# Second layer's experts of a hybrid trunk: plain fp32 products on two column halves of the array, 64 places per expert

## The chip, the cores and the metric

The kernel runs on one core of one Trainium2 chip. The metric is the time of one execution on the device in microseconds (us). TensorE's clock has two levels, 1.2 and 2.4 GHz; the profile gives the granted clock of a stretch as a share, 0.50 and 1.00.

## The reference

Two layers share one trunk. The second layer updates only the 256 latent tokens. Each layer ends with a mixture of 16 experts; every token goes to two experts of one group. Everything is fp32.

```python
def hier_moe(t, rg_w, rg_b, re_w, re_b, w1, w3, w2):
    ...
    out = jnp.zeros_like(t)
    for e in range(N_EXPERTS):
        h = jax.nn.silu(t @ w1[e]) * (t @ w3[e])
        out = out + combine[:, e:e + 1] * (h @ w2[e])
    return out
```

`w1[e]` and `w3[e]` are 1024 x 512, `w2[e]` is 512 x 1024: 2.097 MB each, 6.29 MB per expert and 100.7 MB in a layer. In the second layer the 256 tokens make 512 token-expert pairs. Worked out from the reference's own inputs, its experts get 37, 50, 39, 40, 25, 30, 26, 21, 32, 32, 20, 32, 39, 32, 38 and 19 of them.

## The kernel before

Everything ahead of the experts is done in stages; the change leaves those alone. In a layer's expert part each expert has a fixed number of **places** (`CAP`): 112 in the first layer and 96 in the second. A branch (`overflow`) handles an expert that gets more tokens than places; 50 is the most in layer two, so it isn't taken.

Tokens lie in DRAM as rows (`xrows`). For each expert GpSimd gathers its rows into the tile `XROW` with an indirect DMA (`gather_tokens`), whose row numbers come from a table read into `IDX`. TensorE transposes them (L2357) into the banks `XT`. The products are H1 = rows x W1 and H3 = rows x W3; silu(H1) x H3 is formed by ScalarE and VectorE (tile `GM`), transposed by TensorE (L2367, bank `GT`), and multiplied by W2 into the banks `Y`. ScalarE copies Y into `YROW`, and GpSimd scatters that to `yrows` in DRAM (`store_outputs`). After all experts the two rows of each token are gathered back, combined and written out.

**How a product is made before.** fp32 accuracy comes from splitting: each operand is a high part rounded to fp32r and a low part, the rest. ScalarE rounds a chunk of 1024 weight columns (L1314, `high`), VectorE subtracts (L1932, `low`), and TensorE adds three fp32r products per pair of operands (`three`, L2023): high x high, low x high, high x low. A chunk goes through `parts_r` (or `rows_r`) in one of four buffers; `PER` = 4 chunks make a weight. One expert takes 72 matmuls of 512 columns (24 for each weight), with the tokens as the stationary operand.

**The weights' way in.** SyncE loads whole weights (2.097 MB, L830) into a ring of three slots (`SLOTS`), in the order W1(e), W3(e), W2(e-1). It issues the load that reuses a slot when VectorE has split the last chunk of the weight that was there (`chunk_low`). The first three (W1(0), W3(0), W1(1)) are issued long before the experts start.

**Order on TensorE.** Per expert e: the first chunk of W1(e), the transposes of `GM`(e-1), the other chunks of W1(e), W3(e), W2(e-1), with the transposes of the gathered rows of e+1 after W2(e-1)'s first chunk. The experts 2 to 14 are a hardware loop (`Fori`).

The conditioning stage (`adaptive`, L2126) plays a part below: it makes plain fp32 products with a stationary operand of 32 columns, which `tile_position=(0, c0)` puts at column 0, 32, 64 or 96 of the array, eight per weight.

Of the kernel before, what the change touches and what calls it, by code (L numbers as in the profile page):

```python
# [32 lines left out]
P = 128  # L33
# [37 lines left out]
def tiles_of(l):  # L71
    return TT if l < LAYERS - 1 else 2
# [43 lines left out]
AHEAD, AHEAD_GATES = 3, 4  # L116
CAP = (112, 96)
PARTS_COLS = 2 * ((KD + FE) * max(CAP) + (BUFS - 1) * WIDTH) + CHUNK
# [22 lines left out]
def plan_fills():  # L141
# [19 lines left out]
    for l in range(LAYERS):  # L161
# [99 lines left out]
        add((l, "H1"), (0,), NEXP, False)  # L261
        add((l, "H3"), (1,), NEXP, False)
        add((l, "GT"), (2,), NEXP)
        for half in range(2):
            add((l, "XT", half), (3 + half,), NEXP)
            add((l, "Y", half), (5 + half,), NEXP, False)
    return at
# [60 lines left out]
def build(nc, x, c, ctx_in, c_ctx, ada_w, ada_b, norm1_g, norm2_g, w_in, qk_g, hy_short_w, hy_short_b, hy_f_w1,  # L328
# [11 lines left out]
    with ExitStack() as stack:  # L340
# [3 lines left out]
        def sem(name):  # L344
            return stack.enter_context(nc.semaphore(name))
# [126 lines left out]
        BACK = [R1[:, i * D:(i + 1) * D] for i in range(4)] + [R3[:, (4 + i) * D:(5 + i) * D] for i in range(4)]  # L472
        GM = TMP[:, 1, :]
        ADA_ROWS = TMP[:, 2:4, :]

# [64 lines left out]
        rows_loaded = sem("rows_loaded")  # L540
        y_stored = sem("y_stored")
        back_loaded = [sem(f"back_loaded{i}") for i in range(ROWS_OUT)]
        ht_high = sem("ht_high")
# [212 lines left out]
        def _(sp):  # L756
# [35 lines left out]
            for l in range(LAYERS):  # L792
# [48 lines left out]
                with sp.Fori(1, NEXP - 1) as e:  # L841

                    sp.wait_ge(chunk_low, e * (3 * PER) + (CHUNKS * l - 2 * PER))
                    load_expert("W3", e)
                    sp.wait_ge(chunk_low, e * (3 * PER) + (CHUNKS * l - PER))
                    load_expert("W2", e - 1)
                    sp.wait_ge(chunk_low, e * (3 * PER) + CHUNKS * l)
                    load_expert("W1", e + 1)
                for what, e in (("W3", NEXP - 1), ("W2", NEXP - 2), ("W2", NEXP - 1)):
                    wait_split(sp, loads[load_no[(l, what, e)] - SLOTS][0])  # L850
                    load_expert(what, e)

                sp.wait_ge(flag_ready, l + 1)
                over = sp.value_load(FLAG[0:1, 0:1], min_val=0, max_val=1)
                with sp.If(over > 0):
                    sp.wait_ge(chunk_used, CHUNKS * (l + 1))
                    for j, what in enumerate(("W1", "W3", "W2")):
                        kk = FE if what == "W2" else KD
                        sp.dma_start(ring[:, j, :].rearrange("p (k n) -> p k n", k=kk), expert_source(l, what, 0)) \
                            .then_inc(over_loaded[l][j], 16)  # L860
                    with sp.Fori(1, NEXP) as e:
                        for j, what in enumerate(("W1", "W3", "W2")):
                            b, n, per = over_bank(("Y", T - 1, 1) if what == "W2" else ("H3", FE - 1), T)
                            sp.wait_ge(over_full[l][b], e * per + (n + 1 - per))
                            kk = FE if what == "W2" else KD
                            sp.dma_start(ring[:, j, :].rearrange("p (k n) -> p k n", k=kk),
                                         expert_source(l, what, e)).then_inc(over_loaded[l][j], 16)
                    for key in (("H3", FE - 1), ("Y", T - 1, 1)):
                        b, n, per = over_bank(key, T)
                        sp.wait_ge(over_full[l][b], NEXP * per)  # L870
# [7 lines left out]
        def _(pool):  # L878
# [56 lines left out]
            def store_outputs(l, e):  # L935

                wait_read_e(pool, (l, "Y", 1), e)
                C = CAP[l]
# [21 lines left out]
            for l in range(LAYERS):  # L960
# [15 lines left out]
                for i in range(len(chunks)):  # L976
# [14 lines left out]
                pool.wait_ge(table_written, 16 * 2 * tile_no(l, T))  # L991
                pool.dma_start(IDX[0:CAP[l], :, :], table[l][0:NEXP * CAP[l], :].rearrange("(c e) a -> c e a", e=NEXP)) \
                    .then_inc(index_loaded, 16)
                pool.wait_ge(index_loaded, 16 * (l + 1))
                pool.wait_ge(tok_stored, 16 * tile_no(l, T))
                gather_tokens(l, 0)
                for e in range(1, NEXP):
                    wait_full_e(pool, (l, "XT", 1), e - 1)
# [5 lines left out]
                pool.wait_ge(y_stored, 16 * NEXP * (l + 1))  # L1004
                for t in range(T):
# [9 lines left out]
        def _(act):  # L1015
# [44 lines left out]
            for l in range(LAYERS):  # L1060
# [303 lines left out]

                for p in range(2 * PER):
                    high(0, p)
                    if p == BUFS - 1:
                        round_rows(0)
                    if p == 2 * PER - 2:
                        gate_act(0)  # L1370
                expert(1)
                with act.Fori(2, NEXP - 1) as e:
                    expert(e)
                expert(NEXP - 1)
                for p in range(PER):
                    high(NEXP, p)
                    if p == PER - 2:
                        round_gated(NEXP - 1)
                        copy_outputs(NEXP - 1)
                copy_outputs(NEXP)  # L1380
                act.wait_ge(flag_ready, l + 1)
# [15 lines left out]
        def _(dve):  # L1397
# [147 lines left out]
            for l in range(LAYERS):  # L1545
# [156 lines left out]
                if l == 0:  # L1702
                    dve.wait_ge(rest_loaded, 16 * REST)
                    for m in range(LAYERS):
                        for j in range(2):
                            link(nc.vector.tensor_copy(TOKI[:, m, j, :, 0], TOKF[:, 0, :]))
                            link(ts(TOKI[:, m, j, :, 1], TOKF[:, 0, :], float(P * tiles_of(m) * j), None, ALU.add))
                    link(ts(TOKF[:, 0, :], TOKF[:, 0, :], float(SPILL), None, ALU.add))
# [260 lines left out]

                for p in range(2 * PER):  # L1970
                    low(0, p)
                    if p == BUFS - 1:
                        rows_low(0)
                expert(1)
                with dve.Fori(2, NEXP - 1) as e:
                    expert(e)
                expert(NEXP - 1)
                for p in range(PER):
                    low(NEXP, p)
                    if p == PER - 2:  # L1980
                        gated_low(NEXP - 1)

# [7 lines left out]
        def _(pe):  # L1990
# [152 lines left out]
            for l in range(LAYERS):  # L2143
# [265 lines left out]

                row_transposes(0)  # L2410
                for p in range(2 * PER):
                    chunk(0, p)
                row_transposes(1)
                expert(1)
                with pe.Fori(2, NEXP - 1) as e:
                    expert(e)
                expert(NEXP - 1)
                gated_transposes(NEXP - 1)
                for p in range(PER):
                    chunk(NEXP, p)  # L2420

# [94 lines left out]
```

## Time and profile before

| what | us |
|---|---|
| median of 3 runs | 1871.95 |
| lowest and highest of them | 1864.04, 1872.09 |
| the profiled execution | 1863.37 |
| its span, first to last instruction | 1861.6 |
| layer two's experts, first transposes to last product | 1542.1 to 1837.3 |

Times in a profile are microseconds from the span's start. PE is TensorE (PEld its loads of the stationary operand), DVE VectorE, ACT ScalarE, POOL GpSimd, SPq SyncE's DMA queue. The trace records a plain fp32 matmul as two matmuls, and an fp32r matmul and a transpose as one: `x16` at L2126 is eight matmuls. In DMA views q1 carries the weights and other plain transfers, q0 the indirect ones, and the last figure of each is the time that its packets took, as a share of 16 DMA engines' time.

### The profile page before, as it was taken

What the parts mean: (1) busy time and instruction counts of PE and PEld (TensorE: products, weight loads), DVE (VectorE), ACT (ScalarE), POOL (GpSimd) and SP (SyncE); (2) the same over time, 40 slices, a digit from 0 to 9 for tenths busy, and PEclk for the clock granted to TensorE, in tenths of its full rate; (3) what the DMA queues carried; (4) which work ended last, traced back from release to release, by engine and by line L of the source; (5) the groups of instructions that cost most, each with busy time, mean ns of one, the idle gap of its engine ahead of it and who ended that gap; (6) DMA issues with size and microseconds to landing.
All of it is one profiled execution on the core that took longest, in us unless ns stands there. A gap on an engine that the chain in (4) does not pass through costs nothing.

```text
span 1861.6 us, 24114 instructions
## 1 busy us (share of the span) xinstructions
PE 1607.9 (86%) x8241; PEld 1234.2 (66%) x8241; DVE 1126.1 (60%) x1610; ACT 911.7 (49%) x1430; POOL 465.2 (25%) x413
## 2 busy tenths in 40 slices
PE   4969888999999998689999947779799948999994
PEld 1447675776888876467777725667599836777772
DVE  1562524787133244278889867547727456989885
ACT  0322242452333332368888834344355426888882
POOL 0045631000424250101110136640056711111111
PEclk8879998999999999799999979889999968999997
DMA  9952121000132247969999983130034425999993
GB/s 328 364 148 91 46 90 46 1 1 1 46 136 91 74 178 262 377 236 377 382 378 374 379 280 119 46 136 1 1 120 165 169 101 209 374 356 368 363 364 121
DMA packets 88366, 358.21 MB, mean 192 GB/s; under 512 B 9363, under 2 KB 13956, under 8 KB 75732
## 3 DMA queue, kind: packets, MB, share of 16 engines
q1 hardware_dynamic: 76364, 334.41, 48.1%
q0 software_dynamic: 11184, 22.58, 3.9%
q8 instruction: 53, 0.87, 0.2%
q14 instruction: 37, 0.30, 0.1%
q10 hardware_dynamic: 728, 0.05, 0.0%
HBM read 352.51 MB, written 19.18 MB: 200 GB/s over the span
## 4 chain that ended last, share of the span: by engine, by line
PE 43%; DVE 7%; DMA 5%; POOL 2%; issue 2%; ACT 2%; SPq 0%; DVEq 0%; POOLq 0%; ACTq 0%
PE bank L2023 36%; PE bank L1996 3%; PE bank L2357 1%; DMA ring<-in_exp_w 1%; DMA xrows<-R 1%; DMA yrows<-R,IDX 1%; PE bank L2367 1%; DVE HT L1418 1%; DVE R L1736 1%; POOL HS L957 1%; DVE NMX L1725 1%; PE bank L2197 1%; POOL parts_r L982 1%; DMA R<-yrows,GIDX 1%; PE bank L2126 1%
## 5 line engine op out<-in xcount | busy, mean ns | idle before, releaser
L2023 PE MATMUL bank<-parts_r 128*112 128x512 f32 (+3 forms) x2244 | 545.5, 387 | 8.2 <-ACT R L1348 3.5
L2023 PEld LDWEIGHTS bank<-parts_r 128*112 128x112 f32 (+2 forms) x2244 | 374.0, 175 | 124.9 <-issue 5.3
L1932 DVE TENSOR_TENSOR parts_r<-ring,parts_r 128x1024 fp32r<-128x1024 f32 x288 | 342.3, 1221 | 32.0 <-ACT parts_r L1314 27.0
L982 POOL TENSOR_TENSOR parts_r<-ring,parts_r 128x512 fp32r<-128x512 f32 x145 | 201.4, 1389 | 517.6 <-ACT parts_r L1117 509.2
L1314 ACT CAST parts_r<-ring 128x1024 fp32r<-128x1024 f32 x288 | 299.8, 1054 | 45.1 <-PE bank L2023 37.4
L2023 PE MATMUL bank<-rows_r,parts_r 128*112 128x512 f32 (+2 forms) x764 | 202.6, 367 | 0.0
L2023 PE MATMUL bank<-HT_r,parts_r 128*128 128x512 f32 (+1 forms) x752 | 187.9, 341 | 4.6 <-POOL parts_r L982 3.6
L1117 ACT CAST parts_r<-ring 128x512 fp32r<-128x512 f32 x185 | 114.9, 621 | 131.6 <-PE bank L2023 128.1
L2023 PEld LDWEIGHTS bank<-rows_r,parts_r 128*112 128x112 f32 (+2 forms) x764 | 133.5, 175 | 37.1 <-DVE rows_r L1932 0.3
L1932 DVE TENSOR_TENSOR rows_r<-ring,rows_r 128x1024 fp32r<-128x1024 f32 x96 | 117.4, 1223 | 48.2 <-ACT rows_r L1314 48.2
L2023 PEld LDWEIGHTS bank<-HT_r,parts_r 128*128 128x128 f32 x752 | 130.3, 192 | 22.4 <-POOL parts_r L982 6.6
L930 POOL DMA_INDIRECT R<-xrows,IDX x32 | 32.1, 1002 | 362.4 <-PE bank L2357 343.0
L1314 ACT CAST rows_r<-ring 128x1024 fp32r<-128x1024 f32 x96 | 100.7, 1049 | 9.3 <-PE bank L2023 9.2
L1996 PEld LDWEIGHTS bank<-R 128*128 128x128 f32 x640 | 76.0, 193 | 41.6 <-issue 22.6
L2023 PE MATMUL bank<-HT_r,R_r 128*128 128x512 f32 (+1 forms) x304 | 82.2, 362 | 16.5 <-DVE R L1699 8.3
L1996 PE MATMUL bank<-R 128*128 128x128 f32 x640 | 85.0, 284 | 12.4 <-DVE R L1736 12.3
L982 POOL TENSOR_TENSOR R_r<-ring,R_r 128x512 fp32r<-128x512 f32 x57 | 75.7, 1328 | 59.9 <-ACT R_r L1117 57.0
L2023 PE MATMUL bank<-parts_r,HT_r 128*128 128x512 f32 x168 | 61.3, 429 | 29.1 <-POOL parts_r L982 16.6
L1215 ACT ACTIVATE R<-bank,NMX 128x512 f32<-128x512 f32 (+1 forms) x96 | 59.2, 617 | 46.9 <-issue 18.7
L939 POOL DMA_INDIRECT yrows<-R,IDX x32 | 32.3, 1008 | 197.2 <-ACT R L1348 182.9
L1075 ACT COPY TMP<-bank 128x512 f32<-128x512 f32 x24 | 14.1, 586 | 133.1 <-PE bank L2126 119.8
L2126 PE MATMUL bank<-ring,CC 128*32 128x512 f32 x384 | 56.3, 712 | 23.5 <-DMA ring<-in_ada_w 20.7
(266 smaller groups left out, 2488.3 us busy)
## 6 DMA issues: line engine op xcount, KB each, us to landing
ring<-in_exp_w SPq DMA_DIRECT2D x96, 2048.0 KB, 10.0
ring<-in_ada_w SPq DMA_DIRECT2D x24, 2048.0 KB, 12.0
ring<-in_w_in SPq DMA_DIRECT2D x22, 2048.0 KB, 8.3
ring<-in_w_branch SPq DMA_DIRECT2D x6, 2048.0 KB, 7.7
ring<-in_w_out SPq DMA_DIRECT2D x4, 2048.0 KB, 7.8
ring<-in_w_in SPq DMA_DIRECT2D x4, 1024.0 KB, 8.8
xrows<-R SPq DMA_DIRECT2D x6, 512.0 KB, 13.5
X<-in_x SPq DMA_DIRECT2D x2, 1024.0 KB, 11.8
```

Of the source, the lines that this page charges most:

```text
L930: pool.indirect_dma_start(out=XROW[0:C, :], out_offset=None, in_=xrows[l][:, :], in_offset=bass.IndirectOffsetOnAxis(ap=IDX[0:C, e, 0:1], ...
L939: pool.indirect_dma_start(out=yrows[l][:, :], out_offset=bass.IndirectOffsetOnAxis(ap=IDX[0:C, e, 1:2], axis=0), in_=YROW[0:C, :], in_offs ...
L957: link(nc.gpsimd.tensor_tensor(HS[:, i % 2, 2, :], HS[:, i % 2, 1, :], HALF[:, 0:HEADS], ALU.pow), head_rstd, i + 1)
L982: link(nc.gpsimd.tensor_tensor(dst[:, 1, :], chunk_weights(l, i), dst[:, 0, :].bitcast(F32), ALU.subtract), gate_low, high_no(l, i) - vect ...
L1117: link(nc.scalar.copy(chunk_parts(l, i)[:, 0, :], chunk_weights(l, i)), gate_high, high_no(l, i) + 1)
L1215: read(nc.scalar.activation(PB[:, u % 3, 0:nk], bank(key)[:, 0:nk], ACT.Exp, bias=nm, accum_out=AT[:, g % 2, 1, h:h + 1]), key)
L1314: nc.scalar.copy(WP[b][:, 0, :], src).then_inc(chunk_high, 1)
L1418: ins = ts(HT[:, k, SEQ * s:SEQ * s + SEQ], bank(key)[:, SEQ * s:SEQ * s + SEQ], AM[:, norm, k, s:s + 1], MODS[l][:, (24 if norm else 0) + ...
L1932: tt(WP[b][:, 1, :], src, WP[b][:, 0, :].bitcast(F32), ALU.subtract).then_inc(chunk_low, 1)
L1996: ins = mm(dst, a, b, start=(i == 0), stop=(i == len(pairs) - 1))
L2023: ins = mm(dst, a[p], b[q], start=(first and i == 0), stop=(last and i == 2))
L2126: ins = mm(bank(key)[c0:c0 + 32, :], CC[:, k, :], w[:, k, :], start=(k < 4), stop=(k >= 4), tile_position=(0, c0))
```

## The change

Only the second layer's experts change.

- `CAP` goes from 96 to 64 places.
- No splitting: ScalarE and VectorE no longer make high and low parts, and TensorE multiplies the fp32 weights straight from the ring.
- `columns_hidden`: with 64 places the stationary operand has 64 columns. Two matmuls per k (8 of them), one on array columns 0 to 63 for weight columns 0 to 255, one on columns 64 to 127 for 256 to 511: 16 matmuls of 256 columns for W1 and for W3. H1 and H3 then fill 128 partitions x 256 columns.
- `columns_outputs`: the same for W2, 8 matmuls of 512 columns; Y is one bank, its lower half holding the first 512 output columns, its upper half the rest.
- `columns_gated`: `GM` is transposed by eight matmuls with 64 x 64 tiles against the identity.
- ScalarE copies XT, GT and Y (one bank instead of two), and takes silu of 256 columns; VectorE multiplies 256 columns.
- SyncE issues the load that reuses a slot when the product with the weight that was there is complete (`wait_product`), for every load after W1(1).
- GpSimd stores both halves of Y in one scatter of 128 rows of 512 elements. `IDX` is therefore loaded twice, into partitions 0 to 63 and 64 to 127, and VectorE adds one to the upper half's row numbers once.
- The hardware loops of layer two are written out.

```diff
-CAP = (112, 96)
+CAP = (112, 64)
+HALF_SLOTS = 64
...
+                if l:
+                    for n in range(load_no[(l, "W1", 1)] + 1, len(loads)):
+                        wait_product(loads[n - SLOTS][0])
+                        load_expert(*loads[n][0][1:])
...
+                for row in (0,) if l == 0 else (0, HALF_SLOTS):
+                    pool.dma_start(IDX[row:row + CAP[l], :, :],
+                                   table[l][0:NEXP * CAP[l], :].rearrange("(c e) a -> c e a", e=NEXP)) \
+                        .then_inc(index_loaded, 16)
...
+                def columns_hidden(what, e):
+
+                    key, load = (l, "H1" if what == "W1" else "H3"), (l, what, e)
+                    w = slot_kn(load)
+                    wait_slot(pe, load)
+                    wait_bank_e(pe, key, e)
+                    wait_read_e(pe, (l, "XT", e % 2), e // 2)
+                    for k in range(KD):
+                        for c in range(2):
+                            ins = mm(bank(key)[C * c:C * c + C, 0:256], XG[e % 2][:, k, :],
+                                     w[:, k, 256 * c:256 * c + 256], start=(k == 0), stop=(k == KD - 1),
+                                     tile_position=(0, C * c))
+                    full(ins, key)
+
+                def columns_gated(e):
+
+                    key = (l, "GT")
+                    wait_read_e(pe, (l, "H3"), e)
+                    wait_bank_e(pe, key, e)
+                    for i in range(FE):
+                        for c in range(2):
+                            rows = slice(C * c, C * c + C)
+                            ins = mm(bank(key)[rows, C * i:C * i + C], GM[rows, i:256:FE], ident[rows, rows],
+                                     start=True, stop=True, tile_position=(C * c, C * c))
+                    full(ins, key)
+
+                def columns_outputs(e):
+
+                    key, load = (l, "Y", e % 2), (l, "W2", e)
+                    w = slot(load).rearrange("p (k n) -> p k n", k=FE)
...
+                    for k in range(FE):
+                        for c in range(2):
+                            ins = mm(bank(key)[C * c:C * c + C, :], GTS[:, k, :], w[:, k, 512 * c:512 * c + 512],
+                                     start=(k == 0), stop=(k == FE - 1), tile_position=(0, C * c))
+                    full(ins, key)
...
+                    columns_rows(0)
+                    columns_hidden("W1", 0)
+                    columns_hidden("W3", 0)
+                    columns_rows(1)
+                    for e in range(1, NEXP):
+                        columns_hidden("W1", e)
+                        columns_gated(e - 1)
+                        columns_hidden("W3", e)
+                        columns_outputs(e - 1)
+                        if e + 1 < NEXP:
+                            columns_rows(e + 1)
+                    columns_gated(NEXP - 1)
+                    columns_outputs(NEXP - 1)
```

On TensorE, the last expert of layer two stood so before (`parts_r` and `rows_r` hold the split weights and tokens, `bank_free` tells that a result bank was read):

```order
L2023 MATMUL bank<-parts_r 96x512 [waits chunk_low,bank_free3,bank_free0]
L2023 MATMUL bank<-parts_r 96x512 x5
L2367 MATMUL bank<-ident,TMP 128x96 [waits bank_free2,bank_free1]
L2367 MATMUL bank<-ident,TMP 128x96 x3
L2023 MATMUL bank<-parts_r 96x512 [waits chunk_low]
L2023 MATMUL bank<-parts_r 96x512 x5
...
L2023 MATMUL bank<-parts_r 96x512 [waits bank_free6,chunk_low,bank_free5,bank_free2]
```

And so it stands for one expert now (`slot_loaded` tells that a weight has landed):

```order
L2522 MATMUL bank<-ring,R 64x256 [waits bank_free4,bank_free0,slot_loaded0]
L2522 MATMUL bank<-ring,R 64x256 x15
L2535 MATMUL bank<-ident,TMP 64x64 [waits bank_free2,bank_free1]
L2535 MATMUL bank<-ident,TMP 64x64 x7
L2522 MATMUL bank<-ring,R 64x256 [waits bank_free4,bank_free1,slot_loaded1]
L2522 MATMUL bank<-ring,R 64x256 x15
L2548 MATMUL bank<-ring,R 64x512 [waits bank_free5,bank_free2,slot_loaded2]
L2548 MATMUL bank<-ring,R 64x512 x7
L2510 MATMUL bank<-ident,R 128x64 [waits bank_free3,rows_loaded]
L2510 MATMUL bank<-ident,R 128x64 x7
```

The whole of W1, W3 and W2 now follow each other with one wait each, straight from the ring; the two transposes stand between them, and each is followed by a product that needs ScalarE's copy of some bank.

On SyncE, the loads of layer two and the stores of the token rows, before and then now (`bank_full0` is H1 complete, `bank_full1` H3, `bank_full5` and `bank_full6` Y):

```order
L830 DMA ring<-in_exp_w 128x4096 [waits gate_low] x3
L840 DMA xrows<-R 128x1024 [waits bank_free2,bank_free1]
L840 DMA xrows<-R 128x1024 [waits bank_free4,bank_free3]
L841 UNCONDITIONAL_BRANCH
L841 ISA
L830 ISA [waits chunk_low]
L830 DMA ring<-in_exp_w 128x4096
```

```order
L836 DMA ring<-in_exp_w 128x4096 [waits gate_low] x3
L846 DMA xrows<-R 128x1024 [waits bank_free2,bank_free1]
L846 DMA xrows<-R 128x1024 [waits bank_free4,bank_free3]
L836 DMA ring<-in_exp_w 128x4096 [waits bank_full0]
L836 DMA ring<-in_exp_w 128x4096 [waits bank_full1]
...
L836 DMA ring<-in_exp_w 128x4096 [waits bank_full5]
```

The first load that waits is W3(1): before it waited for the split of W1(0), now it waits for the product with W1(0).

## Rows read from the trace of the kernel before

**Rows 1.** The page's first line: the span.
```profile
span 1861.6 us, 24114 instructions
```

**Rows 2.** Chain of waits, two experts of layer two (start us, us, what).
```profile
1573.04 5.56 PE bank L2023 x24
1578.60 0.45 PE bank L2367 x4
1579.04 11.09 PE bank L2023 x48
1590.13 0.86 PE bank L2357 x8
```

**Rows 3.** Busy PE, PEld, DVE, ACT, POOL; clock, DMA share, GB/s: twelve experts of layer two.
```profile
1572.00:1788.00 216.00, 216.00 (x1014) 156.52 (x1013) 193.37 (x194) 179.21 (x216) 24.56 (x24) 1.00 0.97 365
```

**Rows 4.** DMA of the same twelve experts.
```profile
q1 hardware_dynamic: 5201, 75.78, 92.4%
q0 software_dynamic: 2688, 3.08, 4.3%
...
ring<-in_exp_w SPq DMA_DIRECT2D x36, 2048.0 KB, 9.9
```

**Rows 5.** DMA where loads wait only for DMA: conditioning weights, 30 to 75 us.
```profile
DMA packets 7962, 17.30 MB, mean 385 GB/s; under 512 B 157, under 2 KB 157, under 8 KB 7960
```

**Rows 6.** SyncE's issues of expert loads in layer two: first, second and last.
```profile
1529.89 0.35 SPq L830 DMA_DIRECT2D ring<-in_exp_w  x1
1555.65 0.35 SPq L830 DMA_DIRECT2D ring<-in_exp_w  x1
1814.01 0.33 SPq L830 DMA_DIRECT2D ring<-in_exp_w  x1
```

**Rows 7.** DMA from 1529 and from 1813.5 us: issue to landing.
```profile
ring<-in_exp_w SPq DMA_DIRECT2D x1, 2048.0 KB, 8.6
ring<-in_exp_w SPq DMA_DIRECT2D x1, 2048.0 KB, 9.9
```

**Rows 8.** TensorE, one conditioning product: four column groups, fp32 (start, us).
```profile
107.60 0.59 PE L1996 MATMUL bank<-HT,DF 128*128 128x512 f32 x1
108.12 1.92 PE L2126 MATMUL bank<-ring,CC 128*32 128x512 f32 x16
109.98 1.95 PE L2137 MATMUL bank<-PICK,TMP 128*128 128x2 f32 x16
```

**Rows 9.** TensorE, fp32 products of 256 columns on the whole array.
```profile
1344.30 4.90 PE L1996 MATMUL bank<-IF,R 128*128 128x256 f32 x11
1350.10 3.83 PE L1996 MATMUL bank<-IF,R 128*128 128x256 f32 x17
```

**Rows 10.** The same columns: those products at both clocks, and conditioning.
```profile
1343.70:1349.90 6.20, 6.19 (x15) 4.95 (x16) 3.66 (x6) 0.41 (x1) 0.00 (x0) 0.50 0.00 0
1349.90:1353.70 3.80, 3.80 (x19) 3.36 (x18) 1.81 (x4) 0.76 (x2) 0.00 (x0) 1.00 0.00 0
29.00:53.00 24.00, 14.76 (x64) 5.79 (x56) 5.28 (x14) 2.34 (x6) 0.00 (x0) 0.50 1.04 382
```

**Rows 11.** TensorE and GpSimd at the start of layer two's experts.
```profile
1542.08 1.54 PE L2357 MATMUL bank<-ident,R 96*128 96x96 f32 x8 [22.64 <-DMA R<-xrows,IDX]
1544.19 1.14 PE L2023 MATMUL bank<-parts_r 128*96 128x512 f32 x2 [0.57 <-issue]
1538.34 1.04 POOL L930 DMA_INDIRECT R<-xrows,IDX  x1 [6.91 <-DMA IDX<-table]
```

**Rows 12.** Chain of waits at the end.
```profile
1829.95 7.33 PE bank L2023 x24
1837.79 0.59 ACT R L1348
1838.44 0.72 issue
1839.16 3.07 DMA yrows<-R,IDX
```

More of the change, by code:

```diff
@@ L541, in build @@
         y_stored = sem("y_stored")
+        halves_ready = sem("halves_ready")
+        halves_stored = [sem(f"halves_stored{i}") for i in range(2)]
         back_loaded = [sem(f"back_loaded{i}") for i in range(ROWS_OUT)]
@@ L855, in _ @@
                 with sp.If(over > 0):
[L856 removed]
+                    if l:
+                        wait_product((l, "W2", NEXP - 1))
+                    else:
+                        sp.wait_ge(chunk_used, CHUNKS)
                     for j, what in enumerate(("W1", "W3", "W2")):
@@ L1003, in _ @@
                     store_outputs(l, e)
-                pool.wait_ge(y_stored, 16 * NEXP * (l + 1))
+                if l:
+                    for i in range(2):
+                        pool.wait_ge(halves_stored[i], 16 * (NEXP // 2))
+                else:
+                    pool.wait_ge(y_stored, 16 * NEXP)
                 for t in range(T):
@@ L1363, in expert @@
                         round_rows(e + 1)
[L1365 to L1379, printed above, removed]
@@ L1968, in expert @@
                         rows_low(e + 1)
[L1970 to L1981, printed above, removed]
+                if l == 0:
+                    for p in range(2 * PER):
+                        low(0, p)
+                        if p == BUFS - 1:
+                            rows_low(0)
+                    expert(1)
+                    with dve.Fori(2, NEXP - 1) as e:
+                        expert(e)
+                    expert(NEXP - 1)
+                    for p in range(PER):
+                        low(NEXP, p)
+                        if p == PER - 2:
+                            gated_low(NEXP - 1)
+                else:
+                    dve.wait_ge(index_loaded, 48)
+                    ts(IDX[HALF_SLOTS:P, :, 1], IDX[HALF_SLOTS:P, :, 1], 1, None, ALU.add).then_inc(halves_ready, 1)
+                    for e in range(NEXP):
+                        wait_full_e(dve, (l, "H3"), e)
+                        wait_read_e(dve, (l, "H1"), e)
+                        if e:
+                            wait_full_e(dve, (l, "GT"), e - 1)
+                        read_e(tt(GM[:, 0:256], TMP[:, 0, 0:256], bank((l, "H3"))[:, 0:256], ALU.mult), (l, "H3"))
                 overflow(l)
@@ L2408, in expert, with columns_rows @@
                             row_transposes(e + 1)
[L2410 to L2420, printed above, removed]
+                def columns_rows(e):
+                    key = (l, "XT", e % 2)
+                    pe.wait_ge(rows_loaded, 16 * (NEXP + e + 1))
+                    wait_bank_e(pe, key, e // 2)
+                    for k in range(KD):
+                        ins = nc.tensor.transpose(bank(key)[:, k * C:(k + 1) * C], XROW[0:C, k:D:KD], ident[0:C, 0:C])
+                    full(ins, key)
```

129 lines of the change are left out of this document (109 added, 20 removed).

## Prediction

> **What bounds the kernel now.** I read the chain of waits first, from the end back into layer two's expert part. The reader should see that nothing but TensorE stands on it [rows 2]: 24 matmuls of W2 in 5.56 us, 4 transposes in 0.45, 48 matmuls of W1 and W3 in 11.09, 8 transposes in 0.86, together 17.96 us, the period of every expert there. TensorE is busy 216.00 of 216.00 us over twelve of them, at granted clock 1.00 [rows 3]. So TensorE sets the pace. But the same row shows the DMA engines busy 0.97 of the time at 365 GB/s. Next I therefore asked what the DMA alone would allow. In these twelve experts the queue of the weights takes 92.4% of 216 us for 75.78 MB, which is 379.7 GB/s while it works, and the indirect transfers 4.3%, which is 0.77 us per expert [rows 4]. One expert is then 6.291 / 0.3797 = 16.57 + 0.77 = **17.34 us** of DMA. The conditioning weights, which wait for DMA alone, come in at 385 GB/s [rows 5]; by that it is 16.34 + 0.67 = 17.0 us (0.257 MB of indirect bytes per expert at the same rate). Between TensorE's 17.96 and DMA's 17.0 to 17.34 lies very little, and that is the frame for the whole change: however fast the products become, the weights still have to come in.
>
> **TensorE's time per expert after the change.** The open question is whether two fp32 matmuls on two column halves run at once. The nearest rows are those of the conditioning product [rows 8]: 16 recorded matmuls (8 fp32) of 512 columns in four column groups took 1.92 us. One after the other on the whole array a record of 256 columns costs (4.90 - 0.6) / 10 = 0.43 us at clock 0.50 and (3.83 - 0.37) / 16 = 0.216 us at 1.00 [rows 9, 10], so one of 512 columns 0.43 at 1.00. Four rounds of 0.43 are 1.71 us and the last one's tail 0.2: the 1.92 us are those of four groups at once, without loss. I take the same for two groups. W1: 8 k x 2 records = 16 rounds of 0.216 = 3.45 + 0.2 = 3.65 us; W3 the same; W2: 4 k x 2 records x 0.43 = 3.45 + 0.2 = 3.65. Transposes of the rows: 0.86 us as now, for they are still eight. Transposes of `GM`: 16 records; if pairs run together, 8 x 0.12 = 0.98, one by one at 1.95 / 16 us [rows 8] 1.95; I take 1.3, as tiles of different columns did overlap. Waits for ScalarE's copies, where a product follows the transposes that it needs: 1.0 us (its copy of 512 columns takes 0.59 [rows 12]; two stand in a row). Sum: 3 x 3.65 + 0.86 + 1.3 + 1.0 = **14.1 us**, of which 13.1 is work. That is below 17.0, so the DMA becomes the bound and TensorE waits some 3 us per expert.
>
> One price has no row of its own. The Trainium skill (TensorEngine Tiling, Key Properties) says that a change of tiling mode drains the engine, and this kernel now changes it about six times per expert. The trace shows one such change, from the whole array to column groups: 0.52 us from start to start (107.60 to 108.12) where 0.43 is the rule [rows 8], so 0.09 us. Six of those are 0.5 us per expert, which is inside the 3 us and changes nothing in the sum. The same skill (TensorE: Matmul & The Clock Gate, Measured speedup vs the span model) gives 2.38x for three column tiles; were two tiles that lossy, a round would be 0.27 us and an expert 16.8 us, still under the DMA's 17.34, though barely. The row with four groups shows no such loss.
>
> **What is removed** costs nothing to lose: ScalarE's 179 and VectorE's 193 of 216 us [rows 3] were splitting, hidden behind TensorE. What they gave was early release of the slots, and that has a price at the start.
>
> **The start.** Before, W3(1) was loaded at 1529.89, as W1(0) had been split before any token had come; the next load followed only at 1555.65 [rows 6]. Now W3(1) waits for the product with W1(0). Its way: the gather starts at 1538.34 and the transposes run 1542.08 to 1543.6 at the low clock [rows 11]. I add 1.0 us for the second load of `IDX` (0 if it is hidden beside the first, 2 if it queues behind it), 0.7 for the copy: 1545.3. The product takes 3.65 us at clock 1.00 and 16 x 0.43 + 0.2 = 7.0 at 0.50. The clock is low there now, as TensorE had been idle for 22.64 us [rows 11], so I take 7.0: 1552. The later loads come in time: W2(0) is issued after W3(0)'s product, at 1556, W1(2) near 1561, each while an earlier load is still under way. From 1552 on the DMA never has to wait, as a load is issued some 4 us after its slot's weight landed while two others (11 us) are queued.
>
> **The stream.** 45 loads follow: 94.37 MB / 0.3797 = 248.5 us, and 15 experts' indirect transfers x 0.77 = 11.6: 260.1 us (255.1 at 385 GB/s). The first has a head: alone it took 8.6 us from issue to landing [rows 7], 2.097 / 0.385 = 5.45 of them transfer, so 3.1. The last weight lands at 1552 + 3.1 + 260.1 = 1815.2. Before, it was issued at 1814.01 and landed 9.9 us later, at 1823.9 [rows 6, 7].
>
> **The end.** Before, 13.4 us lay between that landing and TensorE's end at 1829.95 + 7.33 = 1837.3 [rows 12], because the split weights waited for the products ahead. Now TensorE has caught up: 0.1 + 3.65 us, so 1819.0. Behind it lie the copy, the store, the gathers back and the combination: 1861.6 - 1837.3 = 24.3 [rows 1, 12], less 0.5 for one copy instead of two. The span comes to 1842.8, which is **18.8 us less**. So about 9 of the gain is the faster stream, about 10 the shorter end; the later start eats some of the first.
>
> **Against the runs shown.** The profiled execution took 1863.37, its span and 1.8 us more; less 18.8 is 1844.6. It lies 0.7 under the lowest run and 8.6 under the median. The median less 18.8 would be 1853.2. I cannot tell which kind most runs of the new kernel are, and take 1848 between them.
>
> **Rivals.**
> 1. *The DMA is no faster than it is* (its 3% of idle time is not to be had, because single engines' pauses remain). Each load then costs what it does now, 216 / 36 = 6.0 us: the last lands at 1552 + 3.1 + 270 = 1825.1, and the span is 1852.7, 8.9 us less. For it: 365 GB/s at a share of 0.97. Against: 385 in [rows 5]. Chance 14%.
> 2. *The clock stays at 1.2 GHz, and it gets slower.* The new TensorE waits for every weight. For it: the conditioning stage, also bursts that wait for weights, ran 24 us at clock 0.50 with PE busy 14.76 us [rows 10]. Against: at the low clock this kernel's TensorE would have no pauses, and in [rows 10] 6.2 us of fp32 matmuls without a pause end with the clock at 1.00. If all is at 0.50: 3 x 7.0 + 1.5 + 2.6 + 1.0 = 26.1 us per expert, 16 x 26.1 = 418 from 1544.5, span 1986, 124 us more. It decides where an expert takes (1837.8 - 1544.5) / 16 = 18.3 us: 13.1 us of work in 17.3 asks for a mean clock of 0.76, so the time is as before with half of it at 0.50, and slower beyond. Chance 10%.
> 3. *The halves run one after the other.* 3 x 7.1 + 0.86 + 1.95 + 1.0 = 25.1 us per expert, 402 in all, span 1970. Against it stands [rows 8]. Chance 4%.
> 4. *Handshakes eat it*: the loads are issued late, as some product waits for the gather, the copies or a load that came in the wrong turn; at 1.2 us more per expert the gain is gone, span about 1862. For it: one gather of rows per expert sits behind two loads in the queues. Against: a whole expert lies between its issue and its use. Chance 6%.
>
> The forecast keeps 66%. A measurement of this kernel can tell about 0.5%, 9 us, from no change. Faster by more than that (under 1862.6): the forecast, most of rival 1, a little of 2 and 4: 0.77. Same: 0.11. Slower: 0.12, rivals 2 and 3 mostly.
>
> **The range.** Low end: DMA at 385 GB/s (5.0 less), W1(0)'s product at the high clock (3.4 less), transposes at once: 1835 from the profiled execution. High end: rival 1 against the median is 1863; to leave out no more than 2 in 10 it reaches into the clock's rival, to 1878. The forecast's own range is 1835 to 1858.
>
> **What would show each step.** The recorded L2522 and L2548 matmuls in pairs with nearly the same start, 16 rounds in some 3.6 us; PE busy near 0.75 of the loop; DMA share about 1.0 and near 380 GB/s; loads on SyncE every 5.6 to 5.8 us, the first at 1552; TensorE waiting for the ring before each product; granted clock mostly 1.00; the last product 4 us behind the last landing. I am wrong if the clock row of the loop is under 0.75, if the rounds take 0.43 us at clock 1.00, or if an expert still takes 18 us.

## The result, and the profile after

The changed kernel takes 1825.12 us in the median of 4 runs (1812.91 to 1828.26), the kernel before 1871.09 beside it. The ratio is 0.974 (95% interval 0.972 to 0.977): 2.6% faster. I had forecast 1848, with 1835 as the low end of the range: the measured time lies below that range. The way was right, and the gain was more than twice the 18.8 us of my sum.

The page of the changed kernel: the span, the engines' busy time, and the groups of the new products (busy us, mean ns; then idle time ahead of them and its releaser).

```profile
span 1826.4 us, 23363 instructions
PE 1551.4 (85%) x8561; PEld 1160.5 (64%) x8561; DVE 876.2 (48%) x1371; ACT 702.9 (38%) x1206; POOL 463.3 (25%) x414
...
L2522 PE MATMUL bank<-ring,R 128*64 128x256 f32 x1024 | 118.8, 385 | 12.6 <-ACT R L1411 12.3
...
L2548 PE MATMUL bank<-ring,R 128*64 128x512 f32 x256 | 69.8, 695 | 24.0 <-DMA ring<-in_exp_w 23.5
```

In [rows 1] the span was 1861.6; the old span is 35 us longer. TensorE is idle behind DMA, almost only ahead of W2 (23.5 us at L2548; at L2522 the wait is for ScalarE's copy). In [rows 2] it never waited for DMA.

Thirteen experts of layer two, in the columns of [rows 3]:

```profile
core 0: us, PE busy (x) PEld busy (x) DVE busy (x) ACT busy (x) POOL busy (x), PEclk, DMA share, GB/s
1570.00:1780.00 210.00, 179.74 (x1358) 105.50 (x1356) 5.48 (x13) 25.07 (x52) 25.52 (x26) 0.95 1.00 407
```

TensorE is busy 179.74 of 210 us where it was busy without a pause, and DMA stands at 1.00 and 407 GB/s where it stood at 0.97 and 365. VectorE and ScalarE have dropped from 193 and 179 of 216 us to 5.5 and 25 of 210. The granted clock is 0.95, so the low level holds for a tenth of the stretch, and the DMA share stays at 1.00 all the same.

The same stretch in the DMA view, to be held against [rows 4] and [rows 5]:

```profile
DMA packets 7720, 85.44 MB, mean 407 GB/s; under 512 B 1893, under 2 KB 1893, under 8 KB 2707
...
q1 hardware_dynamic: 5627, 81.92, 95.5%
q0 software_dynamic: 2080, 3.32, 4.7%
...
ring<-in_exp_w SPq DMA_DIRECT2D x39, 2048.0 KB, 11.7
```

39 loads in 210 us are one per **5.38 us**, or 16.15 us per expert (17.96 before). While it works, the weights' queue moves 81.92 MB in 0.955 x 210 us, which is **408 GB/s**. Both rates that I had taken as bounds are lower: 379.7 of the same kind (the queue while it works), and 385 as a mean, to be held against 407.

The chain of waits, one expert (the names: L2522 is W1 or W3, L2535 the transposes of `GM`, L2548 W2):

```profile
1591.16 3.67 PE bank L2522 x32
1594.84 1.10 PE bank L2535 x16
1595.94 3.60 PE bank L2522 x32
1599.55 3.58 PE bank L2548 x16
1603.15 12.83 DMA ring<-in_exp_w
1616.02 3.68 PE bank L2548 x16
```

A product takes 3.60 to 3.67 us, the 16 records of the 64 x 64 transposes 1.10. Then the chain runs over the DMA ring for 12.83 us, more than two loads: what TensorE does meanwhile is no longer on it.

**Where the first trace misleads.** Layer two's experts begin with the first table write (L923 before, L945 now). It stood at 1522.95 us before and at 1532.92 in the first trace after. The code ahead of it is the same. The clock in the conditioning stage was not: busy time, clock and DMA from 60 to 95 us, first in this trace, then in a later trace of the same changed kernel, whose first table write stood at 1522.87:

```profile
60.00:95.00 35.00, 34.20 (x112) 13.71 (x116) 14.79 (x18) 8.29 (x17) 0.00 (x0) 0.67 0.73 268
```

```profile
60.00:95.00 35.00, 34.13 (x163) 15.12 (x164) 19.44 (x21) 13.82 (x27) 2.99 (x8) 0.96 0.99 355
```

The kernel before had clock 0.96 there too. So the stages ahead of the change move by up to 10 us between executions of one kernel, and I compare traces from the first table write on. That all 10 us come from these 35 us of the conditioning stage is not shown, only that the late starts go with a low clock there. From the first table write to the end it is 338.6 us before and 293.5 after, 45.1 less, and that agrees with the medians' 46.

### The profile page after: what moved, and what is told of

Same layout as the page of the kernel before. It is cut to its first block, busy times and chain, and to the rows that moved or that the text cites. A ratio compares the mean times of both kernels' runs of the same rounds, so it can differ in the third digit from the quotient of the medians.

```text
span 1826.4 us, 23363 instructions
## 1 busy us (share of the span) xinstructions
PE 1551.4 (85%) x8561; PEld 1160.5 (64%) x8561; DVE 876.2 (48%) x1371; ACT 702.9 (38%) x1206; POOL 463.3 (25%) x414
## 4 chain that ended last, share of the span: by engine, by line
PE 36%; DMA 11%; DVE 7%; POOL 2%; issue 2%; ACT 2%; SPq 0%; POOLq 0%; DVEq 0%; ACTq 0%
PE bank L2117 24%; DMA ring<-in_exp_w 8%; PE bank L2548 4%; PE bank L2090 3%; PE bank L2522 2%; DMA xrows<-R 1%; PE bank L2451 1%; DVE HT L1500 1%; DVE R L1820 1%; POOL HS L988 1%; DVE NMX L1809 1%; POOL parts_r L1013 1%; PE bank L2291 1%; PE bank L2220 1%; DMA R<-yrows,GIDX 1%
## 5 line engine op out<-in xcount | busy, mean ns | idle before, releaser
L2117 PE MATMUL bank<-parts_r 128*112 128x512 f32 (+2 forms) x1380 | 330.4, 381 | 5.0 <-issue 2.2
L2117 PEld LDWEIGHTS bank<-parts_r 128*112 128x112 f32 (+1 forms) x1380 | 236.0, 183 | 64.6 <-issue 2.8
L2016 DVE TENSOR_TENSOR parts_r<-ring,parts_r 128x1024 fp32r<-128x1024 f32 x144 | 170.6, 1221 | 25.0 <-ACT parts_r L1356 24.2
L1356 ACT CAST parts_r<-ring 128x1024 fp32r<-128x1024 f32 x144 | 149.0, 1053 | 25.1 <-PE bank L2117 20.6
L2522 PE MATMUL bank<-ring,R 128*64 128x256 f32 x1024 | 118.8, 385 | 12.6 <-ACT R L1411 12.3
L2117 PE MATMUL bank<-rows_r,parts_r 128*112 128x512 f32 (+1 forms) x476 | 128.7, 352 | 0.0
L2075 DVE TENSOR_TENSOR TMP<-TMP,bank 128x256 f32<-128x256 f32 x16 | 6.7, 422 | 242.8 <-PE bank L2522 242.8
L2522 PEld LDWEIGHTS bank<-ring,R 128*64 128x64 f32 x1024 | 78.5, 138 | 42.2 <-DMA ring<-in_exp_w 8.3
L2090 PEld LDWEIGHTS bank<-R 128*128 128x128 f32 x640 | 76.1, 193 | 41.6 <-issue 22.6
L2117 PEld LDWEIGHTS bank<-rows_r,parts_r 128*112 128x112 f32 (+1 forms) x476 | 87.1, 183 | 17.0
L2548 PE MATMUL bank<-ring,R 128*64 128x512 f32 x256 | 69.8, 695 | 24.0 <-DMA ring<-in_exp_w 23.5
```

The source lines that it names most:

```text
L1356: nc.scalar.copy(WP[b][:, 0, :], src).then_inc(chunk_high, 1)
L2016: tt(WP[b][:, 1, :], src, WP[b][:, 0, :].bitcast(F32), ALU.subtract).then_inc(chunk_low, 1)
L2090: ins = mm(dst, a, b, start=(i == 0), stop=(i == len(pairs) - 1))
L2117: ins = mm(dst, a[p], b[q], start=(first and i == 0), stop=(last and i == 2))
L2522: ins = mm(bank(key)[C * c:C * c + C, 0:256], XG[e % 2][:, k, :], w[:, k, 256 * c:256 * c + 256], start=(k == 0), stop=(k == KD - 1), tile ...
L2548: ins = mm(bank(key)[C * c:C * c + C, :], GTS[:, k, :], w[:, k, 512 * c:512 * c + 512], start=(k == 0), stop=(k == FE - 1), tile_position= ...
```

## The experiments

Each ran beside the kernel before, three rounds unless told otherwise. "Stretch" means first table write to the span's end in its trace.

### 1. The changed kernel again (label repeat)

> The changed kernel again, for a second trace. If the 10 us by which layer two's experts began later in the first trace (first table write at 1532.92 against 1522.95) belong to the single execution, because the conditioning stage ran at granted clock 0.67 instead of 0.96 from 60 to 95 us, then this trace may begin up to 10 us earlier and the stretch from the first table write to the end is again 293 +- 2 us. If they belong to the change, the start is again near 1533.

1823.54 us (1821.79 to 1831.38), ratio 0.978 (0.973 to 0.983). The stretch is 291.8 us, as expected. The first table write stood at 1528.24, halfway between 1522.95 and 1532.92; the later trace at 1522.87 settles that the change does not delay it. The second trace lets my sum be compared stretch by stretch:

| stretch, us | before | my sum | first trace | repeat |
|---|---|---|---|---|
| first table write to first transposes | 19.1 | 20.1 | 12.9 | 13.2 |
| first transposes to the issue of W3(1) | | 8.9 | 7.1 | 7.0 |
| issue of W3(1) to the last product's end | | 267.0 | 250.8 | 247.2 |
| last product's end to the span's end | 24.3 | 23.8 | 22.6 | 24.3 |
| the whole stretch | 338.6 | 319.8 | 293.5 | 291.8 |

My sum is 28.0 us too long against this trace (a gain of 18.8 us, where 338.6 - 291.8 is 46.8): 19.8 of them in the stream of loads, 6.9 ahead of the first transposes, 1.9 at the first product, and -0.5 at the end. All the DMA and the weights' queue of this trace, 1585 to 1765 us:

```profile
DMA packets 6638, 73.78 MB, mean 410 GB/s; under 512 B 1626, under 2 KB 1626, under 8 KB 2303
...
q1 hardware_dynamic: 4866, 70.83, 95.8%
```

70.83 MB are 33.8 loads, one per 5.33 us. 45 such are 239.8 us, 20.3 less than the 260.1 of my sum, so the rate accounts for the whole of the 19.8.

### 2. The splitting's memory traffic put back (label traffic)

Had the DMA sped up because ScalarE and VectorE no longer read and write? Per expert, 12 casts and 12 subtractions come back, with no effect on the output.

```diff
+                    def casts(n):
+                        for i in range(n):
+                            link(nc.scalar.copy(parts_r[:, 1280:2304], KSG[:, 0:1024]))
...
                         columns_gate(e)
+                        casts(4)
                         columns_gated(e - 1)
+                        casts(4)
...
+                            casts(4)
...
+                        for i in range(12):
+                            link(tt(parts_r[:, 8192:9216], KSG[:, 0:1024], KSG[:, 1024:2048], ALU.subtract))
```

> The changed kernel with the splitting's memory traffic put back as work that nobody reads: per expert of layer two 12 fp32r casts of 128x1024 on ScalarE and 12 subtractions of 128x1024 on VectorE, spread so that the copies of the chain wait 1 us at most. Theory 'traffic' (the two engines' reads and writes slowed the DMA to 380 GB/s): the weights' queue falls from 408 GB/s while it works to about 380, a load takes 5.8 instead of 5.38 us, the time rises by some 18 us to about 1843. Theory 'queue' (before, a load was issued later after its forerunners, so single DMA engines paused): the rate stays at 405 to 410 and the time within 4 us of 1825.

1821.98 us (1819.28 to 1829.19), ratio 0.977 (0.972 to 0.982), stretch 292.3. Busy time from 1585 to 1765 us (third and fourth figures with a count are VectorE and ScalarE), and the DMA view from 1580 to 1770:

```profile
1585.00:1765.00 180.00, 152.83 (x1172) 91.18 (x1170) 173.14 (x151) 158.13 (x180) 25.89 (x23) 0.96 1.01 408
```

```profile
DMA packets 7033, 77.53 MB, mean 408 GB/s; under 512 B 1748, under 2 KB 1748, under 8 KB 2482
...
q1 hardware_dynamic: 5103, 74.34, 95.7%
```

VectorE is busy 173 and ScalarE 158 of 180 us, as before the change, and the queue moves 74.34 MB in 0.957 x 190 us, 409 GB/s. The theory of memory traffic is refuted.

### 3. The two halves in turn, not in pairs (label serial)

```diff
-                    for k in range(KD):
-                        for c in range(2):
+                    for c in range(2):
+                        for k in range(KD):
                             ins = mm(bank(key)[C * c:C * c + C, 0:256], XG[e % 2][:, k, :],
```

The same exchange in `columns_outputs`.

> The changed kernel with the two nested loops of a product exchanged: first all k on columns 0 to 63, then all k on columns 64 to 127. If two matmuls run together only when they stand next to each other in the order, a product takes 32 rounds of 0.216 = 6.9 us instead of 3.65, an expert 3 x 7.1 + 0.9 + 1.1 + 1 = 24.3 us, TensorE sets the pace and the time rises by 8.1 x 16 = 130 us to about 1955. If the order does not matter the time stays at 1825.

1891.72 us (1881.06 to 1892.77), ratio 1.011 (1.006 to 1.017): about 1% slower than the kernel before. The stretch is 355.3 us, 16.7 longer than before. So pairing is worth 64 us of stretch, and without it the change gains nothing. But I had expected 130 us. One expert on the chain of waits:

```profile
1603.49 6.29 PE bank L2522 x32
1609.78 1.10 PE bank L2535 x16
1610.88 5.60 PE bank L2522 x29
1616.48 0.22 PE bank L2548
1616.69 0.22 PE bank L2522
1616.91 4.62 PE bank L2548 x15
```

W1 takes 6.29 us, not 6.9 or more, and the 32 and 16 records of W3 and W2 together 10.66, not 14. The chain shows why: around 1616.5 a record of L2548 (W2, columns 0 to 63) stands between two of L2522 (W3, columns 64 to 127). Where the order goes from one half to the other, the last matmuls of the one overlap the first of the other. Inside W1 that is a reading of its duration (32 x 0.216 + 0.2 would be 7.1 us); between W3 and W2 the records show it. TensorE's expert comes to 19.82 us.

This run also carries no splitting and has TensorE as its bound, so it shows the DMA when it isn't pressed:

```profile
q1 hardware_dynamic: 3928, 57.28, 85.9%
...
ring<-in_exp_w SPq DMA_DIRECT2D x27, 2048.0 KB, 8.1
```

From 1585 to 1765 us that is 57.28 / (0.859 x 180) = 370 GB/s while the queue works. It is below even the 379.7 of [rows 4], with none of the splitting's traffic. A load has its landing 8.1 us after its issue, where it was 10 to 11.7 with full queues.

### 4. One load on its way at a time (label depth1)

```diff
                         wait_product(loads[n - SLOTS][0])
+                        wait_slot(sp, loads[n - 1][0])
```

> The changed kernel with each load of layer two issued only after the load before it has landed, so one load at a time is on its way. Theory 'queue' (what a load costs falls when others stand behind it): a load then takes its whole 8.6 us alone, 45 x 8.6 = 387 us of stream, about 145 us more, near 1965, and the bytes over the queue's busy time fall below 380 GB/s. If the DMA's rate did not depend on what is queued, the busy rate stays at 408 and only the pauses of about 3 us per load appear.

1944.13 us (1936.52 to 1947.82), ratio 1.037 (1.032 to 1.042). DMA from 1585 to 1765 us:

```profile
q1 hardware_dynamic: 3183, 46.19, 70.1%
...
ring<-in_exp_w SPq DMA_DIRECT2D x23, 2048.0 KB, 7.7
```

A load takes 7.7 us from issue to landing, a little less than the 8.6 that I had carried over from [rows 7]. The stretch is 409.7 us, 118 longer than in repeat, where I had expected 145. The busy rate is 46.19 / (0.701 x 180) = 366 GB/s. The kernel of experiment 6, whose loads have five places, is the other extreme:

```profile
q1 hardware_dynamic: 4880, 71.01, 95.8%
...
ring<-in_exp_w SPq DMA_DIRECT2D x21, 2048.0 KB, 22.0
```

In the table, "loads under way" is the time from issue to landing over the time per load (the window over the queue's bytes in loads of 2.097 MB).

| kernel | queue's rate while it works, GB/s | issue to landing, us | per load, us | loads under way |
|---|---|---|---|---|
| one load at a time | 366 | 7.7 | 8.17 | 0.9 |
| halves in turn (experiment 3) | 370 | 8.1 | 6.59 | 1.2 |
| before | 379.7 | 9.9 | 5.98 | 1.7 |
| changed, first trace | 408 | 11.7 | 5.38 | 2.2 |
| five places (experiment 6) | 412 | 22.0 | 5.32 | 4.1 |

The rate rises with the number of loads under way, up to about two; four bring 1% more at most (repeat has 411 with two). TensorE's own reading does not order the row: it was busy 123 of 180 us with one load at a time and 173 with the halves in turn, the two lowest rates, and 154 in the changed kernel. What happens inside the DMA is not shown. It fits that each load keeps the queue busy for a part that another load can cover: 5.73 us of busy time per load alone, 5.13 in the changed kernel.

### 5. Small packets (label rows2k)

```diff
-                                 expert_source(l, what, e, "(p k) n -> p k n")) \
+                                 expert_source(l, what, e, "(k p) n -> p k n" if l and what != "W2"
+                                               else "(p k) n -> p k n")) \
```

The token rows are transposed in the matching order.

> The changed kernel, with W1 and W3 of layer two loaded in rows of 2 KB (the layout of the conditioning weights) instead of 16 KB runs. Theory 'packet size' (385 GB/s was the limit of small packets, and I took it for that of the DMA): W1 and W3 come in at 385 while the queue works, 5.45 us instead of 5.14 each, so 30 loads x 0.3 = 9 us more, about 1834, with the weights' queue near 390 GB/s over all. Theory 'queue full' alone: packet size has no part, the rate stays at 408 and the time at 1825.

1837.99 us (1830.51 to 1840.53), ratio 0.981 (0.976 to 0.986), stretch 304.4, 12.6 more than in repeat. All DMA from 1585 to 1765 us (repeat's line stands in experiment 1):

```profile
DMA packets 25335, 69.65 MB, mean 387 GB/s; under 512 B 1539, under 2 KB 1539, under 8 KB 23968
```

387 GB/s, against 410 in repeat with a quarter of the packets. The 385 GB/s of [rows 5] came from packets under 8 KB, 7960 of 7962, so it was no bound for the experts' loads. How high the limit of small packets is stays open: if the W2 loads, a third, still came at 410, the others came at about 376 (an estimate from 387 and 410). The edit changes the size of the packets and the order in which they lie in DRAM together, so which of the two costs was not separated. 12.6 us over the 30 streamed loads of W1 and W3 are 0.42 us each, where I had expected 0.3.

### 6. Two more places for weights (labels five, five_late)

The splitting's buffers stand empty in layer two. Two weights fit there, so five can be loaded ahead instead of three.

```diff
+            s = slot_of(key)
+            return ring[:, s, :] if s < SLOTS else (R3[:, 1280:5376], R1[:, 2048:6144])[s - SLOTS]
...
+                if l:
+                    wait_full(sp, (l, "OUT", 1, T - 1))
+                    load_expert("W3", 1)
+                    load_expert("W2", 0)
...
-                    for n in range(load_no[(l, "W1", 1)] + 1, len(loads)):
-                        wait_product(loads[n - SLOTS][0])
+                    for n in range(late0 + SLOTS + 2, len(loads)):
+                        wait_product(loads[n - SLOTS - 2][0])
```

> The changed kernel with two more places for weights of layer two, in memory that the splitting no longer needs, filled with W3(1) and W2(0) as soon as the output projection is done (about 1505 us). If the stream of loads sets the end, two loads fewer lie behind the first product: 2 x 5.38 = 10.8 us less, about 1814. If the start was set by TensorE or by the gathers rather than by the loads, the gain is under 4 us.

1815.80 us (1806.20 to 1819.18), ratio 0.971 (0.965 to 0.976). The stretch is 281.6, 10.2 less than in repeat, for two loads fewer behind the first product. I had expected 10.8 by the stream and under 4 if something else set the start. A load takes the same time here as in repeat (5.32 and 5.33 us), so the gain is the shorter stream and not a faster one: the stream of loads sets the end. In `five_late` only the moment differs: `sp.wait_ge(slots_ready, 2)` in place of the wait for the output projection.

> As the kernel with five places for weights, but W3(1) and W2(0) are issued when the places of the tokens are known (near the first table write) instead of right after the output projection. Theory 'collision' (in the kernel before, the load of W3(1) issued then lay in front of the small transfers, and that is why its index took 6.70 us to land against 1.84 after the change): from the first table write to the first transposes it takes 17 to 20 us instead of 13, and the time is 4 to 6 us above the early variant, near 1821. If small transfers are not held up by a large one, it takes 13 us and the time is that of the early variant.

The median is 1815.0 (1809.38 to 1822.04), ratio 0.969 (0.964 to 0.974), so the times do not tell the two apart (I had expected 4 to 6 us); the traces do. From the first table write to the first transposes it takes 18.2 us (13.4 in `five`), and the stretch is 285.2, 3.6 longer. Issue to landing of what runs there, `five` first:

```profile
table<-TOKI,SIDX POOLq DMA_INDIRECT x4, 2.1
IDX<-table POOLq DMA_DIRECT2D x2, 8.0 KB, 2.0
R<-xrows,IDX POOLq DMA_INDIRECT x1, 3.6
```

```profile
R<-in_exp_w SPq DMA_DIRECT2D x2, 2048.0 KB, 10.9
table<-TOKI,SIDX POOLq DMA_INDIRECT x4, 6.6
IDX<-table POOLq DMA_DIRECT2D x2, 8.0 KB, 1.8
R<-xrows,IDX POOLq DMA_INDIRECT x1, 3.3
```

The two loads take the table writes from 2.1 to 6.6 us. In the kernel before, the single load issued at 1529.89 [rows 6] met the index read instead (6.70 us on the chain; 1.84 now). The profile of the changed kernel at that place, against [rows 11]:

```profile
1539.26 1.17 POOL L1024 DMA_DIRECT2D IDX<-table  x2 [1.43 <-DMA table<-TOKI,SIDX]
1542.49 1.00 POOL L952 DMA_INDIRECT R<-xrows,IDX  x1 [2.06 <-DMA IDX<-table]
```

Two index reads and their wait cost 1.17 + 2.06 us; one read and its wait cost 0.60 + 6.91 before.

Not all that the start gains is this collision. In the kernel before, the third and fourth table write took 1.50 and 1.97 us ahead of the load's issue, where they take 0.96 now; VectorE was splitting W1(0) at that time:

```profile
1525.64 1.50 POOL L923 DMA_INDIRECT table<-TOKI,SIDX  x1 [0.30 <-issue]
1527.44 1.97 POOL L923 DMA_INDIRECT table<-TOKI,SIDX  x1 [0.30 <-issue]
```

```profile
1525.08 3.50 DVE L1932 TENSOR_TENSOR parts_r<-ring,parts_r 128x1024 fp32r<-128x1024 f32 x3
```

From the first table write to the index read it takes 7.9 us before and 6.3 now, 1.5 less; the index read and its wait account for 4.3. That the splitting slowed the two writes was not tried.

### 7. 64 places alone (label cap64)

```diff
-CAP = (112, 96)
+CAP = (112, 64)
```

In the kernel before. TensorE's loop of layer two is written out as well, so the run changes two things.

> The kernel before with one part of the change alone: 64 places in layer two, splitting and fp32r products as they were (TensorE's loop of layer two written out, since the loop's transposes of 64 rows need it). If the places alone bring something the transposes and gathers get shorter: at most 12 transposes x 0.03 = 0.4 us per expert, 6 us. My theory: 512 columns are streamed whatever the number of places, the pace stays at 17.7 to 18.0 us per expert and the time within 5 us of the kernel before.

1878.49 us (1869.13 to 1882.36, 10 runs), ratio 1.0045 (1.002 to 1.007): 0.5% slower, about 5 us. The pace, 18.50 us per expert, missed my 17.7 to 18.0. Two of its experts on the chain of waits, to be held against [rows 2]:

```profile
1607.22 1.02 PE bank L2357 x8
1608.24 5.66 PE bank L2023 x24
1613.90 0.62 PE bank L2367 x4
1614.52 11.19 PE bank L2023 x48
1625.72 1.02 PE bank L2357 x8
```

The 24 matmuls of W2 take 5.66 us instead of 5.56, eight transposes 1.02 instead of 0.86, four 0.62 instead of 0.45: 18.50 us per expert instead of 17.96. So fewer places as such bring no gain that shows here; what they allow, 64 columns and so two halves, does.

### 8. Changed kernel and five places again, five rounds (labels changed5, five5)

> The changed kernel once more, beside the variant with five places on the same chip, since one difference of 10 us is about what one set of runs can tell. From the first table write to the end 292 +- 2 us, median 1818 to 1830.

> The variant with five places for weights, two of them filled right after the output projection. From the first table write to the end 282 +- 2 us (the stream two loads shorter), and a median 7 to 12 us below that of the changed kernel. If the first trace's 10 us were chance, the medians are within 4 us of each other.

1816.04 us (1815.03 to 1822.87), ratio 0.972 (0.970 to 0.975), and 1812.27 us (1806.39 to 1820.79), ratio 0.969 (0.966 to 0.972). The stretches are 290.4 and 282.0: 8.4 us between them. The medians are 3.8 us apart and the intervals overlap, since the stages ahead move by as much (first table write at 1522.87 and 1530.62). The stretches came as expected. The changed kernel's median lies 2 us below my 1818, and a difference of 7 to 12 us between the medians did not come. The five-place kernel has the shorter stretch in both pairs of traces, but as a whole time the advantage over the changed kernel is not settled.

## Why the prediction was wrong, step by step

**The bound moves from TensorE to DMA: right.** The DMA share of 1.00 and the chain of waits show it, and experiment 6 confirms it by taking loads off the stream.

**Two halves at once: right, shown.** A product took 3.60 to 3.67 us where I had 3.65, and experiment 3 is what is lost without it. The chain has no gap where the tiling mode changes (1591.16 + 3.67 to 1594.84, and 1.10 to 1595.94), so whatever a change of the mode costs is inside these durations. The Trainium skill (TensorE: Matmul & The Clock Gate, Measured speedup vs the span model) has 2.38x for three tiles; for two of 64 columns this trace is nearer to the full factor: 32 x 0.216 + 0.2 = 7.1 us, my estimate of one after the other without overlap, against 3.65 are 1.95x. Against the 6.29 us that the halves in turn took, it is 1.7x.

**TensorE's work per expert: right.** 3.67 + 3.60 + 3.6 + 1.10 + 1.04 = 13.0 us at the high clock against my 13.1. Over the thirteen experts the mean is 179.74 / 13 = 13.8, as a tenth of the time is at the low clock. In an expert of 16.15 us TensorE is then busy 0.86 of the time, where I had said 0.75. It waits some 1.5 us for DMA, not 3, and before W2 rather than before each product (1570 to 1780 us; total, times, longest):

```profile
PE bank L2548 <- DMA ring<-in_exp_w: 20.0, 10, 3.2
PE bank L2522 <- DMA ring<-in_exp_w: 0.3, 1, 0.3
```

**The DMA's rate: the step that failed.** I wrote that one expert is 17.34 us of DMA, or 17.0 at 385 GB/s; it takes 16.15. Both bounds were on one side of the truth. The 379.7 GB/s was a busy rate of a queue that TensorE held back, and the busy rate itself rises when more loads are queued (experiments 3 and 4). The 385 came from small packets (experiment 5). The term "45 loads, 260.1 us" was too long by 19.8 of the 28 us, and at 385 GB/s it would still have been 255.1. Rival 1 went the wrong way altogether: I allowed the DMA to be slower than my bound, and faster only up to 385.

**The start: its sign was wrong.** I added 1.0 us for the second index read. In truth this part takes 5.9 us less than before instead of 1.0 more. 4.3 of them are the index read, now that W3(1)'s later issue has taken a large load out of the small transfers' way; 1.5 lie ahead of that load (experiment 6). The price of that (the stream starts later) I had seen, and not that it buys something. Experiment 6 shows the collision from the other side, at 4.8 us ahead of the first transposes.

**The first product: 1.9 us too long.** I took the low clock for all of it. In repeat it began at 1543.40, and its 32 records were complete when W3(1) was issued at 1548.45, 5.05 us later. The clock rose on the way: it was 0.50 in the first half and 0.95 in the second. The transposes and the first records there:

```profile
1541.43 1.14 PE L2510 MATMUL bank<-ident,R 64*128 64x64 f32 x8 [16.71 <-DMA R<-xrows,IDX]
1543.40 4.80 PE L2522 MATMUL bank<-ring,R 128*64 128x256 f32 x30 [0.82 <-ACT R L1411]
```

**The end: right.** In repeat the last product is released by the ring at 1792.01, some 0.5 us after the transposes that precede it, and takes 3.65 us:

```profile
1786.74 3.65 PE L2548 MATMUL bank<-ring,R 128*64 128x512 f32 x16 [1.25 <-DMA ring<-in_exp_w]
1790.32 1.17 PE L2535 MATMUL bank<-ident,TMP 64*64 64x64 f32 x16
1792.01 3.65 PE L2548 MATMUL bank<-ring,R 128*64 128x512 f32 x16 [0.52 <-DMA ring<-in_exp_w]
```

In the first trace it began 2.5 us later behind its load's issue: 1.65 us of that because the product ahead took 5.30 us instead of 3.65, at a mean clock of 0.68, and 0.9 because that product began that much later behind the same issue.

**The rivals.** The clock did fall at times, but its mean over the loop, 0.95, stayed above the 0.76 at which it decides. The halves ran together. No handshake ate the gain: the DMA share is 1.00.

**The choice of 1848.** The spread of the whole time comes from stages ahead of the change. Placing the forecast 3.4 us above the sum, for that spread, put it further off.

## What to carry to other kernels

When an engine has just stopped being the bound, the next bound cannot be read off as the busy rate of the resource that it held back: that rate is taken with short queues, and it can rise once they are full. Look for a stretch in which the resource is pressed with the same transfers (same run length, same number queued), and if there is none, say that the true rate may lie above every rate read, and let the range reach there. A large transfer issued early is free only if no small transfer of a chain follows it; and a change worth 10 us is judged from an anchor behind the noisy stages, not from the whole span.

## What the runs showed of the hardware that was not expected

- The DMA moved 407 to 410 GB/s with 2 MB loads in long runs and two under way, and 387 with 2 KB rows in two thirds of the loads. While it works, the weights' queue moved 366 with one load at a time, 408 with two and 412 with four.
- 173 us of VectorE and 158 us of ScalarE work in 180 us did not change the DMA's rate (409 GB/s with them, 408 without).
- Matmuls on different column halves overlap across neighbouring products, even with another weight and bank (experiment 3), so order matters less than "one after the other" suggests: 6.29 us against 3.67 in pairs.
- With 64 stationary columns instead of 96, a stream of fp32r matmuls of 512 columns was slower, not faster: 5.66 against 5.56 us for 24, and the fp32 transposes of 64 rows took 1.02 against 0.86 us for eight. In that run TensorE's loop was written out as well, and what causes it was not tried.
